# Block 0 of a streaming layer with PEER: top-k by pairs of heads, and V rows gathered for half the picks of two tokens at a time

**Profiler page.** One profiled execution on the slowest core, in us unless ns is written; L12 is line 12 of the kernel. 1 busy time (PEld: TensorE's weight loads), 2 busy tenths in 40 slices (PEclk: granted clock), 3 DMA queues, 4 the chain that ended last, 5 costly groups with the idle time before them and its releaser, 6 DMA issues. The chain is left out here.

```text
span 3083.7 us, 26492 instructions
## 1 busy us (share of the span) xinstructions
PE 1913.1 (62%) x8413; PEld 800.5 (26%) x8413; DVE 1844.0 (60%) x4846; ACT 352.4 (11%) x790; POOL 2118.6 (69%) x2190
## 2 busy tenths in 40 slices
PE   8986963685787457766764346666786425333446
PEld 4455430333333222342231021123222102000001
DVE  1488868758847885694457764458438585553110
ACT  2222110102111010120010010012000100000000
POOL 0054557766776777677777777777777777777776
PEclk9986986886798768888886668887899656556679
DMA  7698999999999999999999999999999998999887
GB/s 258 219 395 296 387 357 344 383 401 382 386 402 392 331 363 399 400 356 392 402 375 372 327 345 388 389 401 362 377 391 346 351 356 316 350 347 338 294 295 238
DMA packets 384909, 1094.78 MB, mean 355 GB/s; under 512 B 85528, under 2 KB 91296, under 8 KB 384768
## 3 DMA queue, kind: packets, MB, share of 16 engines
q0 software_dynamic: 314032, 952.56, 83.1%
q1 hardware_dynamic: 68272, 131.60, 11.8%
q10 hardware_dynamic: 2464, 8.91, 0.8%
HBM read 1273.98 MB, written 9.44 MB: 416 GB/s over the span
## 5 line engine op out<-in xcount | busy, mean ns | idle before, releaser
L1101 DVE CUSTOM_DVE_ANT_0 ring<-ring,ps 128x1024 f32<-128x1024 f32 x1088 | 1299.7, 1218 | 871.9 <-DMA ring<-in_peer_u_dram,u_idx 846.8
L719 POOL DMA_INDIRECT ring<-in_peer_u_dram,u_idx x1088 | 1029.4, 946 | 491.9 <-issue 271.3
L1515 PE MATMUL ps<-ring,spread 128*32 128x512 f32 x4352 | 774.2, 820 | 906.7 <-DMA ring<-in_peer_v_dram,v_idx 886.9
L719 POOL DMA_INDIRECT ring<-in_peer_v_dram,v_idx x1072 | 1067.7, 996 | 359.2 <-issue 301.0
L1568 PE MATMUL ps<-wbuf,actT 128*128 128x512 f32 (+2 forms) x1536 | 692.3, 603 | 5.1 <-DMA wbuf<-in_w_in_dram 3.5
L1515 PEld LDWEIGHTS ps<-ring,spread 128*32 128x32 f32 x4352 | 149.0, 133 | 1440.2 <-DMA ring<-in_peer_v_dram,v_idx 882.7
L1568 PEld LDWEIGHTS ps<-wbuf,actT 128*128 128x128 f32 (+1 forms) x1536 | 285.2, 193 | 430.2 <-issue 424.2
L1786 PE MATMUL ps<-work,const 128*128 128x128 f32 (+1 forms) x512 | 77.1, 325 | 53.0 <-DVE work L1467 53.0
L796 ACT COPY spread<-weightT 128x16 f32<-128x16 f32 x64 | 14.0, 219 | 802.5 <-PE ps L1515 776.8
L1160 DVE MAX8 work<-work 128x8 f32<-128x128 f32 (+3 forms) x432 | 79.9, 254 | 41.2 <-ACT work L1015 39.0
L1164 DVE FIND_INDEX8 work<-work 128x8 uint32<-128x128 f32 (+3 forms) x432 | 104.0, 261 | 0.0
(11 more groups left out here) (208 smaller groups left out, 1187.2 us busy)
## 6 DMA issues: line engine op xcount, KB each, us to landing
wbuf<-in_w_in_dram SPq DMA_DIRECT2D x55, 1024.0 KB, 11.6
wbuf<-in_peer_w_q_dram SPq DMA_DIRECT2D x40, 1024.0 KB, 11.1
wbuf<-in_w_out_dram SPq DMA_DIRECT2D x20, 1024.0 KB, 11.4
ring<-in_peer_u_dram,u_idx POOLq DMA_INDIRECT x1088, 7.0
ring<-in_peer_v_dram,v_idx POOLq DMA_INDIRECT x1072
x_v<-x_scratch ACTq DMA_DIRECT2D x8, 512.0 KB
out_dram<-x_v ACTq DMA_DIRECT2D x8, 512.0 KB, 7.2
x_in<-in_x_prompt_dram SPq DMA_DIRECT2D x7, 512.0 KB, 23.9
```

The source lines that it names most:

```text
L719: pool.indirect_dma_start(ring[:, at % RING, :], None, table, bass.IndirectOffsetOnAxis(ap=idx, axis=0), bounds_check=bound, oob_is_err=bo ...
L1101: ch.put(v_.tensor_tensor_reduce(out=row, in0=row, in1=ux_ps, scale=1.0, scalar=0.0, op0=ALU.mult, op1=ALU.add, accum_out=hidden[:, k:k + ...
L1515: mm = pe.matmul(ps[j:j + 32, B_ACC + c, :], spread[:, at:at + 32], tile[:, 512 * c:512 * c + 512], start=(t % 32 == 0), stop=(t % 32 == 3 ...
```

**Timings so far.**

| | before |
|---|---|
| time, median of 3 runs | 3080.7 us (3079.3 to 3082.95) |
| the profiled execution | 3085.46 us, span 3083.7 us |
| PE busy | 1913.1 us, 62% |
| DVE busy | 1844.0 us, 60% |
| POOL busy (starting gathers) | 2118.6 us, 69% |
| gathers of U, of V | 1088, 1072 |
| HBM read and written | 416 GB/s over the span |

**Computes.**

```python
q = (xblk @ w_q).reshape(PEER_BLOCK, PEER_HEADS, 2, PEER_HALF)
s = jnp.einsum('thcd,hcnd->thcn', q, sub_keys).astype(jnp.float32)
sv, si = lax.top_k(s, PEER_TOPK)
cand = sv[:, :, 0, :, None] + sv[:, :, 1, None, :]
cidx = si[:, :, 0, :, None] * PEER_KEYS + si[:, :, 1, None, :]
...
top_s, pos = lax.top_k(cand, PEER_TOPK)
expert = jnp.take_along_axis(cidx, pos, axis=-1)
g = jax.nn.softmax(top_s, axis=-1)
u = u_table[expert]
hid = jax.nn.gelu(jnp.einsum('thkd,td->thk', u, xblk).astype(jnp.float32), approximate=False)
v = v_table[expert]
return jnp.einsum('thk,thkd->td', (g * hid).astype(xblk.dtype), v)
```

**Modification.** Top-k of block 0 runs in four pairs of heads instead of two halves, each as soon as the query piece of that pair is there; the query's transposes and similarities stand between the query pieces. VectorE forms 12 dots after the second pair, 12 after the third and 8 at the end of phase 0, instead of 32 after it. The weights of block 0 are made in two halves of 64 picks (heads 0 to 3, then 4 to 7). A V gather of block 0 takes 64 picks of two neighbouring tokens, so V of heads 0 to 3 can be gathered before U of heads 4 to 7 is done; the number of V gathers is the same. The plan holds 8 U quads in phase 0 (none before), 35 U and 25 V quads in phase 1 (43 and 21 before), 60 U and 41 V quads in phase 2 (60 and 45 before); later phases are the same. Some buffers of block 0 move out of the gather ring. The diff's core:

```diff
+def v_half(b, k):
+
+    return k // (P // 2) if b == 0 else 1
+
+
 def v_token(b, i):
 
+    if b == 0:
+        return 32 * (i % 4) + 2 * (i % (P // 2) // 4)
     groups = rows(b) // 32
     return 32 * (i % groups) + i // groups
+
+
+def v_column(b, i):
+
+    return P // 2 * v_half(b, i) + 16 * (i % 4) + i % (P // 2) // 4 if b == 0 else v_token(b, i)
+
+
+def turn(b, half=1):
+
+    return b + 2 if b else half + 1
...
-    "-",
-    ("UUU UUUU - U UU - UUUU U - U UU U U UUUUUUU UUU - U - - UVVVVVVVVV - - V - - VVUU - VVU VU VUVUUVV "
-     "UVU U UV"),
-    ("- UUUU VUVUVVU UUVUU U VUUV UU VU UVUU VUUU VUUVU UVU VU UVU - UVUUV UVUV - VU VUVUVVVUUU - UUVVU VV "
+    "UUUUUUUU",
+    ("UU UUU UU U UU VU VU VU V UV VUV UVU V UVU VUV UVU VU VUV V V V V V V V UU U VU U UU U VU UU"),
+    ("- UUUU UVUU UUVUU U VUU UU VU UVUU VUUU VUUVU UVU VU UVU - UVUUV UVUV - VU VUVUVVVUUU - UUVVU VV "
...
+        if b == 0 and q == SLOTS // QUAD // 2 - 1:
+            self.items.append(("weights", b, 0))
         if q == u_slots(b) // QUAD - 1:
-            self.items.append(("weights", b, 0))
+            self.items.append(("weights", b, 1))
...
+        if b == 0 and q == v_quads(b) // 2:
+            assert ("weights", 0, 1) in self.items
+            self.items.append(("spread", b, P // 2 // PIECE))
...
-        proj_of, pq_of = {0: early[:, 0:IN_W]}, {0: early[:, 0:HC * P]}
+        proj_of, pq_of = {0: wide[:, IN_W:2 * IN_W]}, {0: wide[:, IN_W:IN_W + HC * P]}
...
-                    if k == (SLOTS // 2 if b == 0 else 0):
+                    if b == 0 and k in (SLOTS // 4, SLOTS // 2):
+                        pool.wait_ge(first_experts, k // (SLOTS // 4) + 1)
+                    if k == (SLOTS // 4 * 3 if b == 0 else 0):
                         pool.wait_ge(expert_ready, 2 * b + 1)
...
-                    if b == 0 and k == 0:
-                        pool.wait_ge(expertT_ready, 1)
-                    if k == (PIECE if b == 0 else 0):
-                        pool.wait_ge(v_chosen, b + 1)
-                    if b == 0 and k < PIECE:
-                        gather(order["v", n], v_table, first_v[:, k:k + 1], landed)
-                    else:
-                        gather(order["v", n], v_table, v_idx[:, i, t:t + 1], landed, EXPERTS - 1)
+                    if k == 0 or (b == 0 and k == P // 2):
+                        pool.wait_ge(v_chosen, turn(b, v_half(b, k)))
+                    gather(order["v", n], v_table, v_idx[:, i, c:c + 1], landed, EXPERTS - 1)
...
+                    cols = slice(0, n) if b else slice(P // 2 * k, P // 2 * (k + 1))
+                    act.wait_ge(dots_done, u_before(b) + cols.stop)
+                    ch.put(nc.scalar.activation(hidden[:, cols], hidden[:, cols], ACT.Gelu), gelu_ready)
+                    act.wait_ge(weight_tr, turn(b, k))
...
-                if v != SAMPLE:
+                if v == 0:
+                    side = weightT[:, 0, P // 2 * v_half(0, piece * PIECE):][:, 0:P // 2]
+                    src = side.rearrange("p (j r) -> p r j", j=4)[:, piece % 4 * runs:(piece % 4 + 1) * runs, :]
+                    odd = spread[:, at + 1:at + 1 + PIECE * 32].rearrange("p (r j c) -> p r j c", j=4, c=32)[:, :, :, 31]
+                    ch.put(copy(dst[0:64], src[0:64]))
+                    ch.put(copy(odd[64:128], src[64:128]), spread_ready)
...
-                        if b == 0 and m in early_h:
-                            h_copied(early_h[m], following[early_h[m]])
+                        if b == 0:
+                            if m in (2, 3):
+                                sims_copied(0, m - 1, 1)
+                            query_copied(0, m, 0)
+                            if m in (0, 3):
+                                sims_copied(0, m, 1)
+                            if m == 0:
+                                for n, c in enumerate(following):
+                                    h_copied(n, c, 6 - 2 * n)
+                                load_first()
...
-                            dve.wait_ge(sims_ready, 4 * b + (4 if b == 0 else c // 4 + 1))
+                            dve.wait_ge(sims_ready, 4 * b + (c0 + c) // 4 + 1)
 
                     if b >= UBUF:
                         dve.wait_ge(dots_done, u_before(b - UBUF) + u_slots(b - UBUF))
-                        dve.wait_ge(weight_ready, b - UBUF + 1)
-
-                    for h0, h1 in ((0, PH // 2), (PH // 2, PH)) if b == 0 else ((0, PH),):
+                        dve.wait_ge(weight_ready, turn(b - UBUF))
+
+                    for h0, h1 in (((h, h + 2) for h in range(0, PH, 2)) if b == 0 else ((0, PH),)):
...
+                            if h1 in (4, 6):
+                                th.upto(13 if h1 == 4 else 25)
...
+                        th.upto(33)
...
+                        mm = halves_turned(B_UX if k else B_ACC, 0, weight[:, P // 2 * k:P // 2 * (k + 1)])
+                        mm.then_inc(weight_tr, 1)
+
+            def halves_turned(bank, at, picks):
+                for odd, half in enumerate((slice(0, 64), slice(64, 128))):
+                    mm = pe.matmul(ps[half, bank, at:at + P // 2], picks,
+                                   ident.rearrange("p (j e) -> p e j", e=2)[:, odd, :], start=True, stop=True)
+                return mm
...
-                                       tile[:, 512 * c:512 * c + 512], start=(t % 32 == 0),
-                                       stop=(t % 32 == 31), skip_group_check=True)
+                                       tile[:, 512 * c:512 * c + 512],
+                                       start=(t % 32 == 0 and (v > 0 or q < v_quads(v) // 2)),
+                                       stop=(t % 32 == (31 if v else 30) and (v > 0 or q >= v_quads(v) // 2)),
+                                       skip_group_check=True)
...
-                    if b0 == 0 and p in early_h:
-                        h_transposed(early_h[p], following[early_h[p]], h2T_ready, 2)
+                    if b0 == 0:
+                        if p == 0:
+                            h_transposed(0, following[0], keys_ready, 4, B0_A)
+                        elif p >= 2:
+                            first_similarities(p - 1)
+                        first_query(p)
+                        if p == 0:
+                            h_transposed(1, following[1], keys_ready, 2, B_UX)
+                        if p in (0, 3):
+                            first_similarities(p)
...
-                    pe.wait_ge(q_ready, N_Q)
-                    pe.wait_ge(h2T_ready, 2)
-                    pe.wait_ge(hT_ready, 2 * (following[-1] + 1))
-                    for i in range(4):
-                        query_transposed(0, i, i)
-                    pe.wait_ge(pqT_ready, 4)
-                    for i in range(4):
-                        similarities(0, i, i)
-                    pe.wait_ge(sims_ready, 4)
+                    pe.wait_ge(hT_ready, 4)
                     pe.wait_ge(cache_in, 64)
-                    pe.wait_ge(keys_ready, 4)
-                    transposed(B_UX, P, lambda c: cache_k[:], 1, cache_tr)
+                    transposed(B0_A, P, lambda c: cache_k[:], 1, cache_tr)
                     project(following, grp + 1, range(EARLY))
                     th.step("peer", 0, 0.95)
                     pe.wait_ge(expert_ready, 1)
-                    transposed(0, P, lambda c: expert_f[:, :], 1, expert_tr)
+                    pe.wait_ge(pqT_ready, 4)
+                    for c in range(2):
+                        mm = halves_turned(0, P // 2 * c, expert_f[:, P // 2 * c:P // 2 * (c + 1)])
+                    mm.then_inc(expert_tr, 1)
```

More of the change, by code:

```diff
@@ L208, in v_quad @@
         piece = q // (PIECE // QUAD) + 1
-        if q % (PIECE // QUAD) == 1 and piece * PIECE < rows(b):
+        if q % (PIECE // QUAD) == 1 and piece * PIECE < rows(b) and (b or piece != P // 2 // PIECE):
             self.items.append(("spread", b, piece))
@@ L365, in w_place @@
             return wbuf[:, n % WRING, :].rearrange("p (k n) -> p k n", k=k)
-        early = ring[:, 2:5, :].rearrange("p r n -> p (r n)")
         keys_nat = ring[:, 5:7, :].rearrange("p r (c d) -> p (r c) d", d=PH * 16)
@@ L401, in hymba_peer_program @@
         g_rows = ring[0:KC, 10, 0:P]
-        h2T_0 = ring[:, 9, :].rearrange("p (k t) -> p k t", t=P)
+        h2T_0 = wide[:, 0:D].rearrange("p (k t) -> p k t", t=P)
         off[0] = 0
@@ L422, in hymba_peer_program @@
         spare = WORK - 3 * SLOTS
+        steps_u0 = work[:, spare:WORK].bitcast(U32).rearrange("p (s n) -> p s n", s=3)
         def picked(s, i):
@@ L449, in hymba_peer_program @@
         v_num = v_idx[:, :, :].bitcast(F32)
-        first_v = sb("first_v", [P, PIECE], I32)
         u_gate = sb("u_gate", [P, UBUF, SLOTS])
@@ L454, in hymba_peer_program @@
         weightT = sb("weightT", [P, WTBUF, P])
+        steps_f0 = weightT[:, :, :]
         spread = sb("spread", [P, 2 * PIECE * 32 + 31])
@@ L568, in hymba_peer_program @@
         following = PHASES[1]
```

(86 more changed lines are left out.)

8 lines of the change are left out of this document (1 added, 7 removed).

**Forecast.** The prediction took the stream of row gathers as the bound, one per 1.30 us. Of 23 + 11 = 34 us unused DMA time in block 0 it took 26, forecasting 3055 us, range 3034 to 3073.

**After the run.** New time over old: 1.0036, so close to no change.

The changed kernel takes 3092.29 us (median of 6 runs, 3089.63 to 3093.86), the kernel before beside it 3081.82 us (3075.84 to 3084.55). The ratio is 1.0036, 95% interval [1.0023, 1.0048]: slower by some 11 us. The profiled execution took 3091.77 us, its span is 3090.0 us; the two profiled executions are thus 6.3 us apart, less than the medians (10.5).

A forecast was written before the change was run, and what follows sets the result against it.

The forecast's parts named there:

- the holes of the DMA engines in block 0: Block 0, 100 to 150 and 275 to 300 us: DMA engines 54% and 55% busy; unused 23 + 11 = 34 us, the gain's ceiling.
- Early gathers share the DMA engines with the query weights: Block 0: named as counting against the gain, since early gathers and query weight loads use the same engines; no size given.
- The attention should start earlier: Blocks 1 and 2: attention on VectorE, at 213.5 us before, starts earlier because 32 dots run between the pairs; no size given.
- 16 x 1.30 = 21 us: Plan: four quads, 16 gathers at 1.30 us each, move from the third phase into the first two, 21 us.
- pairs from 100 us on and the first gather near 115: Block 0's top-k: pairs start near 100 us, take 15 us each; U gathers start near 115, some 35 us earlier.
- about 9 us more of VectorE: Block 0's top-k: pairs repeat small operations, costing about 9 us more on VectorE by estimate, counted against the gain.
- the strongest way to a slower end: Between pairs, VectorE stalls on gathered rows, delaying attention and the next phases' indices; holes reappear later: 3092 us; slower 0.11.

**Why the prediction was wrong.**

**The bound was misread.** The prediction took the stream of gathers for the bound everywhere, from a stretch between 800 and 2,800 us, and counted the holes of the DMA engines in block 0 as time to win: 34 us, of which it took 26. The change lost some 11. A gather that is done earlier is worth something only if there is a next one whose index is known and whose buffer is free. In the kernel before, the first gather for block 1, the 177th, starts 2 us after block 1's picks are written (456.6 and 454.2 us). So once block 0's gathers run out, a lead is worth something only if these picks come sooner, and with the change they come 31.9 us later, at 486.1 us. The lead of 62 us at the 161st gather was gone at the 281st, in waits of 16 us for block 0's second V indices, 11 us for block 1's picks and some 36 us for buffers.

**The main cause of the measured outcome** is that the dense work of blocks 1 and 2, from the input product over attention and query product to top-k, which makes the indices of all later gathers, is late from its first product on. The input product is copied at 224.2 us instead of 206.6, the query product at 424.2 instead of 389.3, and phase 2 begins at 592.4 instead of 570.8. With the pairs, the early gathers and the new order undone and only the V gathers of half the picks kept, the input product was on time again (203.6 us) and the time was the old one (0.9999). With the pairs and early gathers kept, the gathers in the old order and all dots behind the pairs, the kernel took 1.0049 of the old time; with its first gather held, in addition, until TensorE had finished the first piece of the input product, that product was copied 6.6 us sooner and the kernel took 1.0012. What each part costs in the change itself is not shown. With the old order alone put back, the query product is copied at 405.5 us, so some 18 of its 35 us of delay come from the dots and V quads that the change's plan puts into the dense work; yet the time is the same within the intervals (1.0029 against 1.0036). That the 16 gathers which the plan moves ahead of phase 2 make up for it is likely, but not shown.

**"Early gathers share the DMA engines with the query weights" was named and not priced**, and it was the weights behind them that mattered, those of the next input product. Their loads are issued at 123.2 us, and the first matmul that needs them starts at 136.2, 13.0 us later, beside the gathers; with no gather beside them the same took 5.4 us (in the old kernel with these loads held by some 20 us) and 6.0 us (with the first gather held). The Trainium skill, in DMA: Bandwidth & Descriptors, Issuing engines are not separate DMA queues, states that DMAs started by different engines run on the same 16 DMA engines and interleave; these three durations agree. The hole of 54% from 100 to 150 us was not free: in the old kernel the matmul comes 8.2 us after the issue (116.5 and 124.8 us) without waiting for the weights, a margin of some 2 to 3 us over the 5.4 to 6.0 that the loads need alone.

**"The attention should start earlier" failed.** The attention of blocks 1 and 2 was to gain from the 32 dots before it running between the pairs (24 do, and 8 at the end of phase 0), and it started 16.4 us later, at 229.9 us. VectorE does have 32 dots done at 200 us instead of 213. But the piece of the input product that the attention needs is copied only at 221.2 us, 7.7 later than the old start of the attention; with the old order and few dots ahead of it, VectorE stood idle 20.1 us for that piece. The other 8.7 us are 23 further dots that the change's own plan puts ahead of the attention. The prediction counted neither.

Of the 17.6 us by which the product is late, TensorE's start makes 11.4: 6.7 because the loads are issued later (2.3 of them by the start of the trace, the rest put down to the broken-up query product) and 4.7 because they land later. At the end of the early part (the product's first 128 matmuls) TensorE is 16.6 us late. Some 3 us of the 5.2 added there are its clock, which fell from 1.00 (2.4 GHz) to 0.50 (1.2 GHz) while it waited 9.6 us for the weights, and stayed there for the first 5 us of the product: the first 80 matmuls took 37.6 us, against 34.4 at the old kernel's pace of 55.1 us for 128. Some 1 us is short waits for weights. A wait of 3.9 us for the indices that VectorE turns only after its dots brings the delay to 20.2; 2.6 are won back. The Trainium skill, in PSUM — Partial Sum Buffer, Engine vs sequencer instructions, states that matmuls start and complete in program order. The trace agrees, with that wait of 3.9 us: the rest of the product stands behind block 0's transposed picks, though it doesn't use them.

**"16 x 1.30 = 21 us" was sized rightly and placed wrongly.** This was the gain from 16 gathers moved out of phase 2 into the phases before it, at 1.30 us each. They do run before phase 2, but phase 2 begins 21.6 us later. With the old order otherwise, moving them made phase 2 begin 15.1 us later and the kernel slower (1.0075 against 1.0029).

**What was right:** pairs from 100 us on and the first gather near 115 (100.4 and 116.1), about 9 us more of VectorE (11.2), the holes filled where they were, and the direction of what was called the strongest way to a slower end: a delayed attention and holes that come back later. Its reason was VectorE stalled on gathered rows between the pairs. It was not stalled there. What delays the attention is the late input product and the 23 dots, of which the last four wait 2.8 us in all for gathered rows. That the 3092 us named there are the measured time is luck, as they were not worked out from these delays.

**What to carry to other kernels.**

Where gathers or loads wait for computed indices, ask first which dense work makes the next indices, and price what an earlier transfer does to its weights: the DMA idle time in front of a product can be the margin that lets it start on time. Before counting on an earlier start, hold a load of the old kernel by as much as the change might: here such a wait of some 20 us cost 16 to 19 us, at least as much as the change. Then look through which waits the delay reaches the rest, as that can differ from the change: here it held up block 0's own gathers. And count the n-th transfer through both traces; a lead that is gone after a few hundred transfers names the stretch to look at.

**What the runs showed of the hardware.**

The first matmul that needs the loaded weights started 5.4 to 6.0 us after the issue with no gather beside the loads, and 13.0 us after it beside gathers that GpSimd starts every 1.3 us. The DMA share in these 13.0 us was 1.01.

While TensorE waited 9.6 us for weights, its granted clock fell from 1.00 (2.4 GHz) to 0.50 (1.2 GHz), and it ran 6 matmuls of 512 columns in the next 5 us, where the old kernel, which didn't wait there, ran 13. After a wait of 2.7 us, in the kernel with the first gather held, it stood at 0.50 for the next 4 us. Each time the early part of the product took some 3 us longer for it.
